# Odd layer rescheduled: output gates in the tail, and the input weights' high halves cast by ScalarE

## The edit

On core 0 (`split_gate` is false there) the change

- takes the cast of the input weights' high part from GpSimd and gives it to ScalarE (`input_w_high`), where it stands in the loop behind `keep`, `opened(m, 0)` and `decay(m)`; GpSimd waits for it (`w_high`) and makes the low part as before;
- reorders TensorE's loop to: first half of u(n), second gate of block n-2, second half of u(n), z(n) for n below 4, first gate of block n-1; z(4) to z(9) come behind the last block;
- computes every sigmoid as a Tanh of half the argument, with scales and biases adapted, so that gates, Tanh and Exp stand next to each other on ScalarE;
- moves the decay rates on VectorE behind the first convolution and shortens them;
- treats the output gates in groups, keeps h and y in one buffer, works on the last block in halves, and sums and stores the output in halves.

On cores 2 and 4 the same loop runs with z(n) in every block and the weights of z still split by GpSimd.

```diff
+SPLIT_OWN = 256
...
-                for z, w in enumerate((wu0, wg0)):
+                for z, w in enumerate((wu0, wg0) if split_gate else (wu0,)):
...
-    step(dve, dve.tensor_scalar(t3[:, :], t2[:, :], 1 / 19, 1 / 17, ALU.mult, ALU.add))
-    for m in (15, 13, 11, 9, 7, 5, 3, 1):
-        step(dve, dve.tensor_tensor(t3[:, :], t3[:, :], t2[:, :], ALU.mult))
-        step(dve, dve.tensor_scalar(t3[:, :], t3[:, :], 1 / m, None, ALU.add))
-    step(dve, dve.tensor_tensor(t3[:, :], t3[:, :], t1[:, :], ALU.mult))
+    step(dve, dve.tensor_scalar(t3[:, :], t2[:, :], 1 / 19, None, ALU.mult))
+    for m in (17, 15, 13, 11, 9, 7, 5, 3):
+        step(dve, dve.scalar_tensor_tensor(out=t3[:, :], in0=t3[:, :], scalar=1 / m, in1=t2[:, :], op0=ALU.add, op1=ALU.mult))
+    step(dve, dve.scalar_tensor_tensor(out=t3[:, :], in0=t3[:, :], scalar=1.0, in1=t1[:, :], op0=ALU.add, op1=ALU.mult))
...
-    split_gate = own >= 256
+    split_gate = own >= SPLIT_OWN
+
+    groups = [(n,) for n in range(RB)] if split_gate else [(0, 1, 2, 3), (4, 5, 6, 7), (8, 9)]
+    group_of = {n: g for g, blocks in enumerate(groups) for n in blocks}
+
+    outs = groups if split_gate else [(0, 1, 2, 3), (4, 5, 6, 7), (8,), (9,)]
+    out_of = {n: g for g, blocks in enumerate(outs) for n in blocks}
+
+    in_blocks = RB if split_gate else 4
+    EARLY_W = KC // 2 if split_gate else 2
     with ExitStack() as ctx:
...
-                def split(n, z, raw, raw_in, used, low):
+                def gate_split(n, raw, raw_in):
                     pool.wait_ge(raw_in, 16 * ((n + 1) // 2))
 
                     if n >= 2:
-                        pool.wait_ge(used, n - 1)
-                    step(pool, pool.tensor_copy(ws[n % 2][:, 2 * z], raw[:, :, :]))
-                    split_low(pool, ws[n % 2][:, 2 * z + 1], raw[:, :, :], ws[n % 2][:, 2 * z]).then_inc(low, 1)
+                        pool.wait_ge(z_made, n - 1)
+                    step(pool, pool.tensor_copy(ws[n % 2][:, 2], raw[:, :, :]))
+                    split_low(pool, ws[n % 2][:, 3], raw[:, :, :], ws[n % 2][:, 2]).then_inc(z_low, 1)
 
                 def split_gates(n):
                     step(pool, pool.tensor_copy(wax_h[:, n], wax[:, n]))
...
 
                 step = c.pool_steps
                 for n in range(1, RB):
-                    split(n, 0, wu[n % 2], wu_in[n % 2], u_made, w_low)
+                    pool.wait_ge(w_high, n)
+                    split_low(pool, ws[n % 2][:, 1], wu[n % 2][:, :, :], ws[n % 2][:, 0]).then_inc(w_low, 1)
                     if n == 1:
                         pool.wait_ge(gate_w_in, 32)
                     split_gates(n - 1)
                     if split_gate:
-                        split(n, 1, wg[n % 2], wg_in[n % 2], z_made, z_low)
+                        gate_split(n, wg[n % 2], wg_in[n % 2])
...
-                def inputs(n):
+                def inputs(n, j):
                     s = n % 2
                     if n >= 1:
                         pe.wait_ge(w_low, n)
                     if n >= 2:
                         pe.wait_ge(u_kept, n - 1)
-                    for j in range(J):
-
-                        if (n, j) != (0, 0):
-                            mm = odd.products(pe, pu[s][:, j, 0:N], (ws[s][:, 0], ws[s][:, 1]), j, waits=(n == 0))
-                    mm.then_inc(u_made, 1)
+
+                    if (n, j) != (0, 0):
+                        mm = odd.products(pe, pu[s][:, j, 0:N], (ws[s][:, 0], ws[s][:, 1]), j, waits=(n == 0))
+                    if j == J - 1:
+                        mm.then_inc(u_made, 1)
 
                 def gate(n):
...
+                inputs(0, 0)
+                inputs(0, 1)
                 gate(0)
                 for n in range(1, RB):
-                    inputs(n)
-                    gates(n - 1, (0,))
-                    gate(n)
-                    gates(n - 1, (1,))
-
-                order = (0, 1, 2, 3, 8, 4, 5, 6, 7, 9)
-
-                def output(t, q):
-                    pe.wait_ge(y_made, q + 1)
-                    if q < KC:
-                        pe.wait_ge((early_in, late_in)[q // HALF], 32)
-                    else:
-                        pe.wait_ge(tail_in, 32)
-                    for half in range(2):
-                        mm = pe.matmul(out_ps[t][:, half, :], yT[:, q, t * P:(t + 1) * P], out_w(q)[:, half * 512:half * 512 + 512],
-                                       start=(q == order[0]), stop=(q == order[-1]))
-                    if q == order[-1]:
-                        mm.then_inc(o_made, 1)
-
-
-                pe.wait_ge(u_kept, RB)
-                for t in range(min(own_tiles, 2)):
-                    for q in order[0:2]:
-                        output(t, q)
-                gates(RB - 1, (0,))
-                for t in range(min(own_tiles, 2)):
-                    for q in order[2:4]:
-                        output(t, q)
-                gates(RB - 1, (1,))
-                for q in order[4:-1]:
+                    inputs(n, 0)
+                    if n >= 2:
+                        gates(n - 2, 1)
+                    inputs(n, 1)
+                    if n < in_blocks:
+                        gate(n)
+                    gates(n - 1, 0)
+
+                if split_gate:
+                    gates(LAST - 1, 1)
+
+                    pe.wait_ge(u_kept, RB)
                     for t in range(min(own_tiles, 2)):
-                        output(t, q)
-
-                pe.wait_ge(g_kept, 2 * J * RB)
+                        for q in order[0:2]:
+                            output(t, q)
+                    gates(LAST, 0)
+                    for t in range(min(own_tiles, 2)):
+                        for q in order[2:4]:
+                            output(t, q)
+                    gates(LAST, 1)
+                    for q in order[4:-1]:
+                        for t in range(min(own_tiles, 2)):
+                            output(t, q)
+                else:
+                    gate(4)
+                    gates(LAST - 1, 1)
+                    for n in range(5, 8):
+                        gate(n)
+                    gates(LAST, 0)
+                    for n in range(8, RB):
+                        gate(n)
+                    gates(LAST, 1)
+
+                    pe.wait_ge(u_kept, RB)
+                    for q in order[0:-1]:
+                        output(0, q)
+
+                if own_tiles > 2:
+                    pe.wait_ge(g_kept, 2 * J * RB)
...
                 def keep(n):
                     act.wait_ge(u_made, n + 1)
...
                         act.wait_ge(conv, n)
                     act.activation(up[:, HIST:].rearrange("p (j m) -> p j m", j=J), pu[n % 2][:, :, 0:N], ACT.Copy)
                     if n >= 2:
-                        act.wait_ge(z_gated, n - 1)
+                        act.wait_ge(mixed, n - 1)
                     act.activation(xc[:, n % 2, :].rearrange("p (j m) -> p j m", j=J), pu[n % 2][:, :, 0:N], ACT.Identity,
-                                   bias=vecs[:, n, 4:5], scale=vecs[:, n, HIST:CW]).then_inc(u_kept, 1)
+                                   bias=vecs[:, n, 4:5], scale=vecs[:, n, HIST:CW])
+                    act.activation(cb[:, n, :], pu[n % 2][:, J - 1, N - HIST:N], ACT.Copy).then_inc(u_kept, 1)
+
+                def opened(n, g):
+                    dst = (r[:, :], ig[:, n % 2, :])[g]
+                    if g == 0 and n >= 2:
+                        act.wait_ge(scanned, n - 1)
+                    for j in range(J):
+                        e = 2 * J * n + J * g + j
+                        act.wait_ge(g_made, e + 1)
+                        act.activation(dst[:, N * j:N * j + N], pg[:, e % 2, 0:N], ACT.Tanh, scale=0.5,
+                                       bias=half_b[:, n, g:g + 1]).then_inc(g_kept, 1)
 
                 def decay(n):
-
-                    if n >= 2:
-                        act.wait_ge(y_made, n - 1)
-                    for g, dst in enumerate((r[:, :], ig[:, n % 2, :])):
-                        for j in range(J):
-                            e = 2 * J * n + J * g + j
-                            act.wait_ge(g_made, e + 1)
-                            act.activation(dst[:, N * j:N * j + N], pg[:, e % 2, 0:N], ACT.Sigmoid,
-                                           bias=vecs[:, n, 5 + g:6 + g]).then_inc(g_kept, 1)
-                        if g == 0:
-                            act.wait_ge(z_made, n + 1)
-                            act.activation(sg[:, n % 2, :], pz[:, n % 2, 0:own], ACT.Sigmoid)
                     act.wait_ge(g_kept, 2 * J * n + J)
 
                     if n >= 1:
                         act.wait_ge(b_in, n)
-                    act.activation(th[:, :], r[:, :], ACT.Tanh, scale=rates[:, 1, n:n + 1])
-                    act.activation(a[:, n % 2, :], r[:, :], ACT.Exp, scale=rates[:, 0, n:n + 1])
+                    for_a, for_th, for_b = (rates[:, k, n:n + 1] for k in range(3))
+                    if n == LAST:
```

(239 more changed lines are left out.)

84 lines of the change are left out of this document (43 added, 41 removed).

## What the kernel has to compute

```python
def odd_layer(x, h0, conv_buf, ln, w_in, conv_w, conv_b, w_a, b_a, w_x, b_x, lam, w_out):
    u, gate = jnp.split(rmsnorm(x, ln) @ w_in, 2, axis=-1)
    full = jnp.concatenate([conv_buf.astype(u.dtype), u], axis=1)
    xc = conv_b
    for tap in range(CONV_W):
        xc = xc + full[:, tap:tap + T] * conv_w[tap]
    xb = xc.reshape(B, T, RNN_BLOCKS, RNN_BW)
    r = jax.nn.sigmoid((jnp.einsum('btnc,ncd->btnd', xb, w_a).reshape(B, T, D_RNN) + b_a).astype(F32))
    i = jax.nn.sigmoid((jnp.einsum('btnc,ncd->btnd', xb, w_x).reshape(B, T, D_RNN) + b_x).astype(F32))
    log_a = -LRU_C * r * jax.nn.softplus(-lam.astype(F32))
    a = jnp.exp(log_a)
    b = jnp.sqrt(-jnp.expm1(2.0 * log_a)) * (i * xc.astype(F32))
    _, h = lax.associative_scan(_lru_combine, (a, b), axis=1)
    y = (h.astype(x.dtype) * jax.nn.silu(gate)) @ w_out
    return x + y, h[:, -1].astype(x.dtype), new_buf
```

## Where the time went without the edit

| | before |
|---|---|
| median of 3 runs | 856.12 us (852.23 to 857.04) |
| the profiled execution: its own time, its span | 855.49 us, 853.9 us (core 0) |
| spans of cores 2, 4 | 835.7, 590.7 us |
| spans of cores 1, 5, 6 | 634.7, 639.7, 634.6 us |
| core 0, busy over the span: PE, DVE, ACT, POOL | 92%, 59%, 50%, 22% |
| core 0, 698 to 810 us, busy in each 14 us: PE | 14.00 in each |
| the same: DVE, ACT | 10.20 to 13.59, 12.63 to 13.48 |
| the same: POOL | 0 to 7.09 |

### Its profile

How to read it: one execution, slowest core, us unless ns; L and a number is a source line. 1 busy time by engine, 2 the same in 40 slices (tenths; PEclk the granted TensorE clock), 3 DMA queues, 4 the chain that set the end, 5 groups by cost and what they waited for, 6 DMA issues and landing times. The chain is left out here.

```text
span 853.9 us, 11563 instructions; the slowest of 8 cores (24.4 to 853.9 us)
## 1 busy us (share of the span) xinstructions
PE 786.7 (92%) x4444; PEld 622.6 (73%) x4444; DVE 500.9 (59%) x798; ACT 426.0 (50%) x659; POOL 188.3 (22%) x197
## 2 busy tenths in 40 slices
PE   4999999998998969997999989699998889999994
PEld 3878798776777858894667657577887778888851
DVE  5441302466455456996666666744325869999863
ACT  5540125574112345666445554533225279999992
POOL 2510000001121213342113222422000526345000
PEclk9999999999999979999999999999999989999997
DMA  8931214104123560004300000164221612213330
GB/s 286 295 96 36 72 60 136 50 37 125 38 76 95 187 180 13 19 8 171 77 1 2 1 1 1 42 207 147 74 74 67 169 50 70 78 50 110 113 124 29
DMA packets 68865, 74.02 MB, mean 87 GB/s; under 512 B 5426, under 2 KB 53698, under 8 KB 68802
## 3 DMA queue, kind: packets, MB, share of 16 engines
q1 hardware_dynamic: 63906, 66.32, 25.7%
q10 hardware_dynamic: 4896, 6.89, 2.2%
HBM read 58.23 MB, written 14.96 MB: 86 GB/s over the span
## 5 line engine op out<-in xcount | busy, mean ns | idle before, releaser
L785 PE MATMUL l_pz<-l_w_even_high,l_x_even_high 128*128 128x512 f32 (+2 forms) x256 | 95.9, 374 | 13.9 <-DVE l_w_even_low L196 12.7
L2814 PE MATMUL l_rg_u<-l_x_odd_high,l_rg_w_parts 128*128 128x512 f32 x320 | 101.9, 394 | 3.1 <-DVE l_x_odd_low L196 3.1
L785 PE MATMUL l_pz<-l_w_even_low,l_x_even_high 128*128 128x512 f32 (+2 forms) x256 | 93.1, 364 | 0.0
L785 PE MATMUL l_pz<-l_w_even_high,l_x_even_low 128*128 128x512 f32 (+2 forms) x256 | 93.0, 363 | 0.0
L988 PE MATMUL l_scores<-l_KT,l_QT 96*128 96x512 f32 (+3 forms) x192 | 74.4, 515 | 1.8 <-ACT l_KT L1140 1.8
L2814 PEld LDWEIGHTS l_rg_u<-l_x_odd_high,l_rg_w_parts 128*128 128x128 f32 x320 | 60.9, 190 | 16.2 <-DVE l_x_odd_low L196 3.3
L785 PEld LDWEIGHTS l_pz<-l_w_even_high,l_x_even_high 128*128 128x128 f32 x256 | 49.0, 191 | 23.7 <-DVE l_x_even_low L196 10.5
L1343 POOL TENSOR_SCALAR l_att_diag<-l_ident,l_att_rden 128x128 f32<-128x128 f32 x64 | 37.7, 603 | 118.6 <-DVE l_att_rden L1401 116.1
L2814 PE MATMUL l_rg_u<-l_x_odd_low,l_rg_w_parts 128*128 128x512 f32 x160 | 63.0, 394 | 0.0
L1362 ACT ACTIVATE l_pr<-l_scores,l_score_maxima 128x896 f32<-128x896 f32 (+7 forms) x64 | 47.0, 739 | 20.8 <-DVE l_score_maxima L999 20.0
L196 DVE TENSOR_TENSOR l_w_even_low<-l_w_even,l_w_even_high 128x512 fp32r<-128x512 f32 (+2 forms) x40 | 23.5, 618 | 55.4 <-ACT l_w_even_high L191 55.2
(11 more groups left out here) (280 smaller groups left out, 1794.1 us busy)
## 6 DMA issues: line engine op xcount, KB each, us to landing
l_w_even<-in_w_in_even SPq DMA_DIRECT2D x24, 256.0 KB, 3.5
l_out_w_raw<-in_w_in_odd SPq DMA_DIRECT2D x10, 512.0 KB, 5.6
l_out_w_raw<-in_w_out_even SPq DMA_DIRECT2D x8, 512.0 KB, 5.9
l_out_res<-in_x_p SPq DMA_DIRECT2D x8, 512.0 KB, 4.7
mid_l_x_mid<-l_out_y SPq DMA_DIRECT2D x8, 512.0 KB, 2.9
l_qm<-in_x_p SPq DMA_DIRECT2D x6, 512.0 KB, 8.6
l_x_even_low_space<-mid_l_cqk SPq DMA_DIRECT2D x8, 320.0 KB, 5.0
l_wu<-in_w_in_odd SPq DMA_DIRECT2D x5, 512.0 KB, 6.7
```

What stands on the lines that cost most here:

```text
L785: mm = pe.matmul(z[:, 0, 0:n], x[:, k, i * P:(i + 1) * P], w[:, m % PARTS, 0:n], start=(k == 0 and part == 0), stop=(k == KC - 1 and part ...
L2814: mm = pe.matmul(out, w[:, k, :], x[:, k, ts], start=(k == 0 and part == 0), stop=(k == KC - 1 and part == 2))
```

## Expected

TensorE bounded core 0's odd layer before; afterwards a loop through ScalarE's cast and GpSimd's low part would. Front about 2 us earlier, periods +70, last u +4, tail about 6 less: net +66, 922 us, range 902 to 942.

## Measured

The kernel now needs 8.2% more time.

| | before | after |
|---|---|---|
| median | 856.58 us (852.23 to 858.59, 4 runs) | 926.85 us (924.01 to 927.5, 4 runs) |
| ratio, 95% interval | | 1.082 [1.077, 1.087]: slower |
| spans of cores 0, 2, 4 in the profile | 853.9, 835.7, 590.7 us | 925.9, 885.3, 629.8 us |

The account below looks back on a forecast made before the run.

Parts of the forecast that it names:

- the tail: Core 0, from the end of the last block's u to the end: about 6 us shorter through fewer table loads and halves.
- the ring: Core 0's odd layer: u(n+1) waits for u(n), copies, gate, decay, cast and low part; seven periods cost +70 us.
- weights that come in time: Counter-case, core 0: u(n+1)'s weights come before u(n) ends; period 13.7 us, kernel about 840 us; faster given 0.03.
- The period: Core 0's odd layer, one block's u to the next: 23 us with signals plus 2.5 us cold start, 25.5 us.
- TensorE's wait: Core 0, within each period: TensorE waits about 9 us for want of weights.
- The cold start: Core 0, u after each wait: matmuls slower after idling, 2.5 us added per block.
- The front: Core 0, ahead of u(2): it starts about 2 us earlier because the decay rates leave the front.
- The last u: Core 0, last block's u: longer by the gate and the cold start, +4 us.

## Review

### Why the prediction was right, and the term that missed

The forecast was 922 us, 66 us more than before; the kernel took 926.85 us, by the spans 72.0 us more. The 6 us between the two are the tail, which missed by 6.5; the other terms together missed by 0.5 the other way.

**Cause, forecast: the cast sits in a ring.** The forecast said that the cast of the weights of u(n+1), put on ScalarE behind keep(n), the first gate and the decay, cannot begin before u(n) has ended, so that u(n+1) waits for the whole chain. This is what happened, and it is the main cause of the 70 us that the kernel lost: TensorE waited 69.0 us in eight waits for the low parts of the weights, which GpSimd makes behind that cast. With the same cast, by the same engine, at the same place of its loop but one block ahead, the kernel took 839.13 us instead of 926.85: all of the loss came back, and 15 us more (853.89 us before, on the same chip), which is what the rest of the change is worth without the ring. Its period of 13.7 us and its time are also what the forecast gave for weights that come in time, 13.7 us and about 840. With the cast only moved ahead of the three decay passes it took 899.83 us, 26.4 us less than the change by the spans; the 3.4 us of these passes in each of eight turns are 27. That ScalarE simply had too much to do is excluded by the first of these runs, where it did the same 13.9 us of work within 14 us instead of 26.

**The period, from one block's u to the next: forecast 25.5 us, measured 25.56 (15.49 before).** The parts held as well: copies, first gate, decay and cast on ScalarE were put at about 8 us and GpSimd's low part at 2.4, and in one turn they took 8.4 (808.41 to 816.78) and 2.44; TensorE's wait was put at about 9 us and was 8.6 on the average (69.0 / 8). The forecast took passes of the kernel before and only re-ordered them, and they nearly kept their lengths (2.40 to 2.43 us for the low part, 1.15 to 1.23 for a decay pass).

**The cold start: forecast 2.5 us per block, measured 2.5, the size by luck.** The forecast rested on output products that took twice as long after an idle of 3.00 us; how many matmuls of u would be slow it did not work out, so that its 2.5 us came out is luck. TensorE's granted clock was 0.76 in a window of 26 us of the changed kernel and 1.00 where the weights came ahead. The eight first halves of u behind a wait took 63.5 us in all, against 5.47 us each at full speed: 19.8 us more, or 2.5 each. Three matmuls in a row took 1.28 us just after a wait of 9.5 us (820.29 to 821.57, granted clock 0.50) and 0.68 us in a second half (781.00 to 781.68, granted clock 1.00), that is 427 and 227 ns each: the lower of the engine's two levels, 1.2 GHz, against 2.4 GHz. The Trainium skill, page "TensorE: Matmul & The Clock Gate", section "Wait — 56ns, not 53.3ns?", gives 426.7 ns for a matmul of 512 columns at the lower level, and the trace agrees with 427; at the upper level it gives 215.7 ns, and here the trace's 227 decides.

Wait and cold start together, 69.0 + 19.8 = 88.8 us, are what the kernel with the cast one block ahead gave back (925.9 - 837.3 = 88.6 us of span).

**The front: forecast 2 us earlier, measured 2.1, by luck.** u(2) began at 691.20 instead of 693.34 us. The forecast named only the decay rates, which left the front of the layer, and counted the ring in seven periods from u(2) on. But u(2) itself already waited, the first of the eight waits, for which the forecast put down nothing: with the cast one block ahead it began at 683.13 us. So the front gained 10.2 us, and the ring took 8.1 of them back; two misses cancelled.

**The last u: forecast +4 us, measured +3.1**, for the gate between its halves (1.40) and its cold start (1.66).

**The tail, from the end of the last block's u to the end: forecast 6 us shorter, measured 0.5 us longer. This is the step that failed.** The forecast counted the chain through ScalarE and VectorE: fewer loads of ScalarE's function tables, halves in the last block. That chain did shorten: the last y came 25.4 us behind the end of u(9) (909.55 - 884.11) instead of 28.6 (841.22 - 812.65), and what follows the last product, the sum and the store, took 7.7 us instead of 9.0: 4.5 us in all. Table loads fell from three to two per block, because the gates are now Tanh and Exp follows them without a load; before, Exp behind Sigmoid and Tanh took one:

```profile
L3406 ACT ACT_TABLE_LOAD x9 | 11.5, 1283 | 0.2
L3408 ACT ACT_TABLE_LOAD x9 | 11.5, 1283 | 0.2
```

The Trainium skill, page "ScalarE: Activation LUTs", section "Table sets: the hidden batching unit", has Exp and Tanh in one set. The trace agrees, with loads only at the root and at the return to Exp.

What the forecast left out is TensorE in the tail. Six output gates, 10.7 us, had moved there, and all 40 output matmuls stood behind the last gate product. TensorE worked from 884.11 to 918.25 us without a pause, and the last product ended 8.7 us behind the last y; before, 3.7 us. These 5.0 us ate the 4.5. Neither limit alone explains it: with the late gates cut to an eighth the tail fell by 0.75 us, with the first output products moved ahead it did not fall, and with both it fell by 3.1 us, until the late y of blocks 4 to 7 held TensorE up. So of the 6 us that failed to come, about 3 are shown to be held by TensorE's work and order together; the rest is only argued to be the late y.

**A gain off the path.** GpSimd no longer works beside the convolution in the change: the mean pass of the convolution on VectorE fell from 1.84 to 1.28 us, 16.8 us over the 30 passes. But VectorE was not what the end waited for, and in the ring it idled 98.8 us before its product with the input gate.

### What to carry to other kernels

When work moves to another engine, do not ask only whether that engine has room; ask behind which wait of its program the work now stands, and follow that wait back. Work that prepares the next block must be issued before the program's first wait for the end of the present one, or a whole block ahead if buffers allow; here the second was the difference between 927 and 839 us at equal work. And when work is moved into a tail because an engine idles there, add up that engine's work in the tail, and see what stands in order behind it, before the gain is booked.

### What the runs showed of the hardware

The cost of u's cold start did not shrink with the wait ahead of it. With the cast moved ahead of the three decay passes, TensorE's eight waits fell from 69.0 to 41.5 us, 8.6 to 5.2 us each, but the eight first halves of u took 64.5 us, not less than the 63.5 us of the longer waits. So the time came back from the wait alone: 27.5 us less of it, and 26.4 us less in the span.
